# S5 states issued in two halves, the first one unit earlier, with image units in three PSUM banks

## The edit

In the states of rounds 2 to 7 c of 0 and 1 are issued one unit earlier than c of 2 and 3, on TensorE and on ScalarE; at that earlier unit they stand ahead of `outputs(q - 2)`. The waits for the round's input table and scan inputs go with the first half. Rounds 0 and 1 keep both halves together. Image units use banks 0 to 2 in turn, from unit 15 on each product waits for the unit three back, and the first eight channel transposes use bank 3, so that states no longer wait for their copies, nor these transposes for the copies of states. SyncE's stream is as it was.

```diff
-    turns_done = {q: sum(turn_unit[m] < i for m in turn_unit) for i, q in state_at.items()}
     output_at = {13 + 3 * q: q for q in range(NQ)}
+    state_half_at = {(i if q < 2 or half else i - 1, half): q for i, q in state_at.items() for half in range(2)}
+    FIRST_X = last_unit[3] + 1
+
+    def unit_bank(i):
+        return i % 4 if i < FIRST_X else i % 3
...
     def turn_bank(m):
-        return 5 if m >= 12 and m % 2 else 4
+        return 3 if m < 8 else 5 if m >= 12 and m % 2 else 4
...
                 if i >= 4:
-                    pe.wait_ge(conv, i - 3)
+                    pe.wait_ge(conv, i - 3 if i < FIRST_X + 3 else i - 2)
                 t = spans[s]
-                o = ps[:, i % 4, 0:t.stop - t.start]
+                o = ps[:, unit_bank(i), 0:t.stop - t.start]
...
                 pe.wait_ge(vev, m - 1 if m >= 13 else m)
-                pe.wait_ge(sev, C * NQ if m >= 11 else C * states_done[turn_unit[m]] - 1)
+                if m >= 8:
+                    pe.wait_ge(sev, C * NQ if m >= 11 else C * states_done[turn_unit[m]] - 1)
...
-            def states(q):
-                pe.wait_ge(tgot, 16 * (q + 1))
-                pe.wait_ge(ugot[q % 3], 16 * T * (q // 3 + 1))
-                if q == 0:
-                    pe.wait_ge(ev, NT)
-                if turns_done[q]:
-                    pe.wait_ge(vev, turns_done[q])
-                for c in range(C):
+            def states(q, half):
+                if half == 0:
+                    pe.wait_ge(tgot, 16 * (q + 1))
+                    pe.wait_ge(ugot[q % 3], 16 * T * (q // 3 + 1))
+                    if q == 0:
+                        pe.wait_ge(ev, NT)
+                for c in (2 * half, 2 * half + 1):
...
                 product(i)
-                if i in state_at:
-                    states(state_at[i])
+                for half in range(2):
+                    if (i, half) in state_half_at:
+                        states(state_half_at[i, half], half)
                 if i in output_at:
                     outputs(output_at[i])
```

More of the change, by code:

```diff
@@ L1353, in middle @@
                 r0, rb = ROWS["conv"][0], ROWS["conv_b"][0]
-                nc.scalar.activation(z_t[:, n % NZ, 512 * s:512 * s + 512], ps[:, i % 4, :], ACT.Identity, bias=k.cols[:, rb + c:rb + c + 1], scale=k.cols[:, r0 + 12 + c:r0 + 13 + c]).then_inc(mid, 1)
+                nc.scalar.activation(z_t[:, n % NZ, 512 * s:512 * s + 512], ps[:, unit_bank(i), :], ACT.Identity, bias=k.cols[:, rb + c:rb + c + 1], scale=k.cols[:, r0 + 12 + c:r0 + 13 + c]).then_inc(mid, 1)
             def keep(m):
@@ L1369, in sines, with states @@
                 nc.scalar.activation(cos, cos, ACT.Sin, scale=TURN).then_inc(sins, 1)
-            def states(q):
+            def states(q, half):
                 bre, bim = bu[q % 2]
-                if q >= 2:
+                if half == 0 and q >= 2:
                     act.wait_ge(std, q - 1)
-                if q == 0:
+                if half == 0 and q == 0:
                     act.wait_ge(uout[0], 16)
-                for c in range(C):
+                for c in (2 * half, 2 * half + 1):
                     act.wait_ge(smm, q * C + c + 1)
@@ L1463, in neighbours @@
                 dve.wait_ge(mid, i - 11)
-                z = ps[:, i % 4, :].rearrange("p (r t) -> p r t", t=GRID)
+                z = ps[:, unit_bank(i), :].rearrange("p (r t) -> p r t", t=GRID)
                 o = z_t[:, n % NZ, 512 * s:512 * s + 512].rearrange("p (r t) -> p r t", t=GRID)
@@ L1479, in inputs @@
                 k0 = CCH + 64 * s if s < 2 else 0
-                nc.vector.tensor_copy(o[:, :, k0:k0 + size // T], ps[:, i % 4, 0:size].rearrange("p (k s) -> p k s", s=T).rearrange("p k s -> p s k")).then_inc(conv, 1)
+                nc.vector.tensor_copy(o[:, :, k0:k0 + size // T], ps[:, unit_bank(i), 0:size].rearrange("p (k s) -> p k s", s=T).rearrange("p k s -> p s k")).then_inc(conv, 1)
             def keep(m):
```

## The computation

```python
z = h @ w_in                                   # 1024 tokens, 2048 columns
u = z[..., HY_COLS:]                           # S5 inputs, 512 columns
st_f, st_b = s5_states(u, *s5_par, init_f, init_b)   # scans forward and backward
y = concat([hyena_branch(z[..., :HY_COLS], ...),     # short_conv_rows, then long_conv twice
            s5_readout(u, st_f, st_b, *s5_out)])
x = x + g1 * (y @ w_out)
```

## The kernel as it stood

| | |
|---|---|
| median of 3 runs | 2343.63 us (2343.17 to 2344.91) |
| span of the profiled execution | 2341.4 us, 2.2 us below the median |
| TensorE busy | 2265.2 us, 97% |
| VectorE busy | 1932.0 us, 83% |
| ScalarE busy | 1386.8 us, 59% |
| GpSimd busy | 322.8 us, 14% |

### Its profile

How to read it: one execution, slowest core, us unless ns; L and a number is a source line. 1 busy time by engine, 2 the same in 40 slices (tenths; PEclk the granted TensorE clock), 3 DMA queues, 4 the chain that set the end, 5 groups by cost and what they waited for, 6 DMA issues and landing times.

```text
span 2341.4 us, 28076 instructions
## 1 busy us (share of the span) xinstructions
PE 2265.2 (97%) x10776; PEld 1764.4 (75%) x10776; DVE 1932.0 (83%) x1344; ACT 1386.8 (59%) x956; POOL 322.8 (14%) x193
## 2 busy tenths in 40 slices
PE   7998999999999889999999999999999999999998
PEld 3346878875668568888888888888888888888886
DVE  6979798666965688988988889888888898898888
ACT  3135223242232466776777767768777677687777
POOL 1646000000000000120210201202102012021011
PEclk9999999999999889999999999999999999999999
DMA  6765445375733678999999999999999999999998
GB/s 239 300 255 202 126 125 154 88 300 210 257 128 117 257 293 323 410 356 390 388 360 411 363 373 411 355 390 390 358 412 362 372 410 356 387 393 357 414 364 345
DMA packets 204115, 731.66 MB, mean 312 GB/s; under 512 B 15491, under 2 KB 61483, under 8 KB 182999
## 3 DMA queue, kind: packets, MB, share of 16 engines
q1 hardware_dynamic: 196368, 701.90, 77.8%
q0 software_dynamic: 5328, 21.50, 3.2%
q10 hardware_dynamic: 2360, 7.47, 0.8%
HBM read 683.64 MB, written 47.17 MB: 312 GB/s over the span
## 4 chain that ended last, share of the span: by engine, by line
PE 69%; DVE 2%; issue 1%; ACT 0%; DMA 0%; POOL 0%; DVEq 0%; POOLq 0%; ACTq 0%
PE psum L2578 19%; PE psum L2552 10%; PE psum L2553 10%; PE psum L2554 10%; PE psum L2537 4%; PE psum L2538 4%; PE psum L2539 4%; PE psum L2521 2%; PE psum L2075 1%; PE psum L2110 1%; PE psum L2076 1%; PE psum L2077 1%; PE psum L2510 1%; DVE arena L2264 0%; DVE arena L2259 0%
## 5 line engine op out<-in xcount | busy, mean ns | idle before, releaser
L2680 DVE TENSOR_TENSOR w_low<-w_raw,w_high 128x4096 fp32r<-128x4096 f32 (+2 forms) x288 | 1162.6, 4063 | 69.6 <-ACT w_high L2600 67.2
L2600 ACT ACTIVATE w_high<-w_raw 128x4096 fp32r<-128x4096 f32 (+2 forms) x286 | 958.3, 3354 | 387.1 <-PE psum L2578 174.0
L2552 PE MATMUL psum<-w_high,x_high 128*128 128x512 f32 x1024 | 403.4, 394 | 0.0
L2554 PE MATMUL psum<-w_high,x_low 128*128 128x512 f32 x1024 | 398.8, 390 | 0.0
L2553 PE MATMUL psum<-w_low,x_high 128*128 128x512 f32 x1024 | 398.7, 389 | 0.0
L2552 PEld LDWEIGHTS psum<-w_high,x_high 128*128 128x128 f32 x1024 | 192.2, 188 | 43.8 <-DVE w_low L2680 5.2
L2554 PEld LDWEIGHTS psum<-w_high,x_low 128*128 128x128 f32 x1024 | 192.2, 188 | 40.5
L2553 PEld LDWEIGHTS psum<-w_low,x_high 128*128 128x128 f32 x1024 | 192.3, 188 | 38.2
L2578 PE MATMUL psum<-w_high,a_high 128*128 128x512 f32 x700 | 218.4, 393 | 0.0
L2578 PE MATMUL psum<-w_low,a_high 128*128 128x512 f32 x700 | 215.9, 390 | 0.0
L2578 PE MATMUL psum<-w_high,a_low 128*128 128x512 f32 x700 | 215.7, 389 | 0.0
(11 more groups left out here) (421 smaller groups left out, 3149.8 us busy)
## 6 DMA issues: line engine op xcount, KB each, us to landing
w_raw<-in_ex_w_gate SPq DMA_DIRECT2D x64, 2048.0 KB, 13.4
w_raw<-in_ex_w_up SPq DMA_DIRECT2D x64, 2048.0 KB, 14.9
w_raw<-in_ex_w_down SPq DMA_DIRECT2D x64, 2048.0 KB, 13.4
w_raw<-in_ex_w_gate SPq DMA_DIRECT2D x64, 768.0 KB, 4.5
w_raw<-in_ex_w_up SPq DMA_DIRECT2D x64, 768.0 KB, 6.0
w_raw<-in_ex_w_down SPq DMA_DIRECT2D x48, 1024.0 KB, 13.5
arena<-in_mod_w SPq DMA_DIRECT2D x16, 1024.0 KB, 6.8
arena<-in_mod_w SPq DMA_DIRECT2D x16, 512.0 KB, 8.4
```

What stands on the lines that cost most here:

```text
L2552: nc.tensor.matmul(o, xt_h[:, x], h[:, f], start=kk == 0, stop=False)
L2554: last = nc.tensor.matmul(o, xt_l[:, x], h[:, f], start=False, stop=kk == KD - 1)
L2600: nc.scalar.activation(high[n % NHI][:, 0:w], raw[n % NS][:, 0:w], ACT.Copy).then_inc(hi_done, 1)
L2680: nc.vector.tensor_tensor(low[n % NS][:, 0:w], raw[n % NS][:, 0:w], high[n % NHI][:, 0:w].bitcast(F32), ALU.subtract).then_inc(lo_done, 1)
```

## A guess before measuring

TensorE was taken to bound stage `mix`, with late tables in a loop through SyncE's 17 us block. Loop terms of 15.55 us plus 4.8 us of clock gave 20.3 us, so 2364 us, range 2350 to 2371.

## Timing with the edit

The edit cost 0.9% of the run time.

The changed kernel takes 2365.43 us (median of 4 runs, 2363.70 to 2368.21) against 2344.27 us for the kernel before on the same chips: a ratio of 1.009, 95% interval 1.0078 to 1.0102, so 0.9% slower, 21 us. The forecast was 2364. The profiled execution has a span of 2364.2 us, 22.8 above that of before. From the end of unit 13 on the changed part is 20.1 us longer.

A forecast was written before the change was run, and what follows sets the result against it.

The forecast's parts named there:

- only the first table is late: SyncE's queue: it catches up after round 2's table, rounds run at TensorE's own length; +1.2 us, 2345; chance 0.08.
- the tables land in time: TensorE's first halves: tables land before being asked for, only removed waits count; -7.9 us, 2335.7; chance 0.07.
- The short loop: SyncE's loop: smallest block 16.77 and landing 4.2, each loop 25.8 us; 9.1 us slower, 2353; chance 0.10.
- the clock lost at all six pauses: TensorE behind every table pause: clock falls, 1.28 to 1.9 us each; 2367 to 2371 us; chance 0.20.
- outputs 0 end later: TensorE stands 7.93 us for round 2's table, so outputs of round 0 end at 303.52, not 294.23: +9.29.
- round to outputs 1: Loop of q=3: block 17.28, landing 4.5, plus 4.83 make 26.61 us against 25.17: +1.44.
- to outputs 2: Loop of q=4: 27.46 us against 29.79, the old round holding the 3.55 and 1.28 us: -2.33.
- to outputs 4: Loop of q=6: block 17.67, landing 6.2, plus 4.83 make 28.70 us against 23.95: +4.75.
- after it: After the loop of q=7, outputs follow without a first half ahead of them: -1.36 us.
- The step that failed: Clock loss behind pauses: 1.2 us each for two long ones, half that for four short ones; 4.8 us in all.
- even odds: Four pauses of 2.5 to 2.8 us, clock loss between 0 and 1.9 each; half of 1.2 was taken.
- What I had put at nothing: The turn still waiting for VectorE's keep, products needing the unit three back, transposes moved to another bank: no cost.

The follow-up runs named there:

- Both halves late: Changed kernel with both halves of the states at unit 8+3q again, banks and dropped waits kept: 2340.95 against 2343.46 us for the kernel before, ratio 0.9989.
- tables ahead of stores: Changed kernel with SyncE issuing round q+3's input table ahead of the 8 stores of outputs q: 2352.72 against 2343.46 us for the kernel before, ratio 1.0033.
- round 2 together: Changed kernel with round 2's halves kept together at unit 14, rounds 3 to 7 as changed: 2354.43 against 2343.46 us for the kernel before, ratio 1.0044.
- when the block was longer: Changed kernel with 8 of 16 tap loads issued as two halves each, rounds 1 to 7: 2373.68 against 2345.13 us for the kernel before, ratio 1.0117.
- with tables in time: Changed kernel with round 2's halves together and SyncE's input table ahead of the stores: 2343.94 against 2343.46 us for the kernel before, ratio 1.0001.
- the stores could go last: Changed kernel with round 2's halves together and stores of outputs 0 to 4 a unit later: 2339.97 against 2345.13 us for the kernel before, ratio 0.9980.

## Afterwards

### Why the prediction was right

The mechanism is the forecast one, in the place and by the chain that it named: a table late by SyncE's order, TensorE standing ahead of outputs, and the next block behind those outputs. Both halves late, tables ahead of stores and round 2 together each take away the pauses that the theory gives them. The rival that only the first table is late fell with the five later pauses, and that the tables land in time with all six. The short loop fell with landings of up to 6.0 us, and the clock lost at all six pauses with the two that kept it.

By the terms of the sum, from the end of unit 13 on. Measured is the changed kernel less the one before; rounds go from block start to block start, the first row from the end of unit 13, the last from the end of outputs 5 to the start of outputs 6:

| term | forecast | measured |
|---|---|---|
| outputs 0 end later | 9.29 + clock 1.2 | 13.92 - 3.36 = 10.56 |
| round to outputs 1 | +1.44 | 27.55 - 25.17 = +2.38 |
| to outputs 2 | -2.33 | 27.02 - 29.79 = -2.77 |
| to outputs 3 | +1.92 | 27.21 - 25.78 = +1.43 |
| to outputs 4 | +4.75 + clock 1.2 | 30.76 - 23.95 = +6.81 |
| to outputs 5 | +1.84 | 27.45 - 24.31 = +3.14 |
| after it | -1.36 | 18.69 - 20.11 = -1.42 |
| sum | 15.55 + 4.8 (the two above, and 4 x 0.6 for the other pauses) = 20.35 | 20.13 |

Its closeness is in part luck, two errors against each other. **The clock was sized too low**: a first half and its outputs took 7.10, 6.31, 7.21 and 6.31 us behind four pauses and 4.76 behind two, 7.9 us lost where I had 4.8. The step that failed is the one that took 1.28 us from the states behind the 3.55 us pause for what any fall costs; it was some 2.4 us behind each of the two long pauses, where I had 1.2, and 1.6 us behind each of the two short ones that lost clock. **The tables were less late**: they landed in 4.1, 5.0, 5.4, 6.0 and 4.3 us where the earlier trace rows gave 4.5 to 6.2, 1.5 us less together, and the blocks were 85.2 us together instead of 86.2. One block started 30.8 us after the one before, beyond the 26 to 29 foretold; the 4.23 us pause lies between them. Round 2's pause was 6.66 for 7.93, since TensorE came 2.2 us later there and SyncE only 1.5, and the table landed in 3.8 us for 4.2.

Whether each short pause loses clock was left at even odds, and two of four did. It is not the length of the pause alone: 1.89 us brought the lower clock here, 2.87 us in the run with round 2 together did not. The Trainium skill, "TensorE: Matmul & The Clock Gate", section "HAM oscillation — how this bites in real kernels", tells of waits of about 3 to 5 us with every tile behind them cold. The two longest pauses here, 6.66 and 4.23 us, agree (granted clock 0.64 and 0.63 behind them). It does not say the same of shorter waits, so that the forecast read too much into it when it took it for all six: of the four of 1.5 to 2.3 us two were cold, and all six only when the block was longer.

The Trainium skill, "DMA: Bandwidth & Descriptors", section "Issuing engines are not separate DMA queues", has the sequencer's time to start a DMA as usually small beside the transfer. One issue of local taps, some 0.5 us, stands here beside a landing of 1.9 us (16 KB). But 33 issues in a row held SyncE for 17 us, and moving the table ahead of eight of them took away every pause of rounds 3 to 7; of such a row that sentence says nothing.

What I had put at nothing held, with one exception: the turn that still waits for VectorE's keep. In the change it costs 0.4 us, with tables in time 3.4, by way of weights that are late behind the same block. I had looked at SyncE's queue for what the moved step needs, and not for what else runs out of lead once TensorE is earlier.

### What to carry to other kernels

Before a step is moved ahead, read off when each thing that it waits for is issued and lands, and follow the queue that issues it in program order: here the table stood behind 17 us of issues, and the busy shares of the engines moved by no more than one per cent of the span (TensorE from 97 to 96). Where the step's end also releases that queue, the lateness is a loop and is paid every round. Order such a queue by what is needed next; here the stores could go last.

### What the runs showed of the hardware

An issue's cost on SyncE hardly goes by its bytes: 8 loads of 40 KB took 3.6 us, 0.45 each, a table of 512 KB 0.52 to 1.05, and 16 loads of 16 KB, over 16 partitions each, 7.6 to 9.0, 0.48 to 0.56 each. Where 8 of these became 16 of 8 KB over 8 partitions, the 24 took mostly 9.24 us. At 0.48 us a whole one that leaves 0.34 for a half, an estimate; whether the partitions or the bytes make the half cheaper is not shown. A pause as short as 1.89 us brought TensorE to the lower clock in the changed kernel (0.73 over the stretch behind it), and one of 2.87 us passed without in the run with round 2 together; work with no use in the pauses kept the clock up (1.00) and paid for itself, 5.8 us.
